# TensorE's wait for a gathered row moved from the transfer to VectorE's count

## What was changed

For a row that is split by columns TensorE waits until VectorE has added its half, and no longer for the transfer itself. GpSimd, before it gathers into a slot, waits for TensorE's count alone where TensorE read the row before; where only VectorE read it, for VectorE's count as it was.

```diff
@@ -2674,10 +2674,10 @@
             if GATHER_END <= m < GATHER_END + U_RING:
                 pool.wait_ge(s_dot, S0 + DOTS[GATHER_END] - U_RING + m - GATHER_END + 1)
             elif before >= AHEAD_ROWS:
-                if by_vector(before):
-                    pool.wait_ge(s_vsum, S0 + VECTOR_SUMS[before] + 1)
                 if by_tensor(before):
                     pool.wait_ge(s_sum, S0 + TENSOR_SUMS[before] + 1)
+                else:
+                    pool.wait_ge(s_vsum, S0 + VECTOR_SUMS[before] + 1)
             arrived, slot, _ = v_slot(m)
             pool.indirect_dma_start(slot[:], None, io["peer_v"][0],
                                     bass.IndirectOffsetOnAxis(ap=rows_of(m), axis=0)).then_inc(arrived, 16)
@@ -2902,7 +2902,11 @@
                 for h in range(2):
                     pe.matmul(acc[0:SAM, h, :], twins[:], tile_sum[:, h * BANK:(h + 1) * BANK], start=False, stop=False, skip_group_check=True)
             pe.wait_ge(s_diag, S0 + k + 1)
-            slot = row_in(pe, m)
+            if by_columns(m):
+                pe.wait_ge(s_vsum, S0 + VECTOR_SUMS[m] + 1)
+                slot = v_slot(m)[1]
+            else:
+                slot = row_in(pe, m)
             for h in (1,) if by_columns(m) else range(2):
                 ins = pe.matmul(banks_of(t)[0:rows, h, :], diag[k % DIAGS][:, 0:rows], slot[:, h * BANK:(h + 1) * BANK],
                                 start=(m == first_of(t)), stop=(m == last_of(t)), skip_group_check=True)
```

## The computation

```python
idx = jnp.take_along_axis(cidx, pos, axis=-1)
g = jax.nn.softmax(top, axis=-1).astype(xb.dtype)
ue = u[idx]
ve = v[idx]
act = jax.nn.gelu(jnp.einsum('bd,bhkd->bhk', xb, ue), approximate=False)
return jnp.einsum('bhk,bhkd->bd', g * act, ve)
```

## The kernel as it stood

| | us |
|---|---|
| median of 3 runs (lowest, highest) | 3645.22 (3641.21, 3652.84) |
| the profiled execution, its own time | 3644.32 |
| its span in the profile | 3642.5 |
| TensorE busy | 3358.2 (92%) |
| VectorE busy | 2936.4 (81%) |
| GpSimd busy | 2097.5 (58%) |
| ScalarE busy | 1510.6 (41%) |

### Its profile

How to read it: one execution, slowest core, us unless ns; L and a number is a source line. 1 busy time by engine, 2 the same in 40 slices (tenths; PEclk the granted TensorE clock), 3 DMA queues, 4 the chain that set the end, 5 groups by cost and what they waited for, 6 DMA issues and landing times. The chain is left out here.

```text
span 3642.5 us, 46234 instructions
## 1 busy us (share of the span) xinstructions
PE 3358.2 (92%) x13366; PEld 2202.2 (60%) x13366; DVE 2936.4 (81%) x6932; ACT 1510.6 (41%) x3205; POOL 2097.5 (58%) x1831
## 2 busy tenths in 40 slices
PE   8999899989999987988699999999978799999987
PEld 7787655444444545666588888788854355655622
DVE  5499764277987977999988889888889899997765
ACT  5225575122442222333344454444534344544432
POOL 6221144055655655777766667666665566666675
PEclk9999999999999998999799999999988899999999
DMA  6415664698999998999999999999999999999999
GB/s 214 131 36 150 142 173 144 202 382 306 374 343 381 354 351 333 371 376 380 394 403 403 380 407 402 399 403 399 394 393 385 362 410 407 397 393 409 379 409 373
DMA packets 443320, 1224.46 MB, mean 336 GB/s; under 512 B 65250, under 2 KB 153478, under 8 KB 442047
## 3 DMA queue, kind: packets, MB, share of 16 engines
q0 software_dynamic: 239616, 872.52, 61.7%
q1 hardware_dynamic: 177162, 313.45, 24.8%
q10 hardware_dynamic: 26293, 35.54, 2.9%
HBM read 1129.03 MB, written 92.31 MB: 335 GB/s over the span
## 5 line engine op out<-in xcount | busy, mean ns | idle before, releaser
L2682 POOL DMA_INDIRECT late_v_rows<-in_peer_v,late_kept_idx x573 | 544.3, 950 | 213.7 <-issue 133.6
L2669 POOL DMA_INDIRECT late_u_rows<-in_peer_u,late_kept_idx x320 | 491.2, 1535 | 266.9 <-DVE late_dots L3275 214.0
L3275 DVE CUSTOM_DVE_ANT_0 late_u_rows<-late_u_rows,open_rows_ps 128x1024 f32<-128x1024 f32 x432 | 521.7, 1208 | 11.1 <-DMA late_u_rows<-in_peer_u,late_expert_idx 10.7
L3310 DVE SCALAR_TENSOR_TENSOR late_x<-late_v_rows,late_weights,late_x 128x1024 f32<-128x1024 f32 x368 | 470.7, 1279 | 0.0
L2824 PE MATMUL open_q_and_scores_ps<-table_h_T_upper,table_u_T_upper 128*128 128x512 f32 x1024 | 424.3, 414 | 0.0
L2824 PE MATMUL open_q_and_scores_ps<-table_h_T_lower,table_u_T_upper 128*128 128x512 f32 x1024 | 402.6, 393 | 0.0
L2824 PE MATMUL open_q_and_scores_ps<-table_h_T_upper,table_u_T_lower 128*128 128x512 f32 x1024 | 401.5, 392 | 0.0
L2682 POOL DMA_INDIRECT late_u_rows<-in_peer_v,late_kept_idx x259 | 243.5, 940 | 121.1 <-issue 32.4
L1844 POOL DMA_INDIRECT open_u_rows<-in_peer_u,late_expert_idx x115 | 161.6, 1405 | 259.4 <-DVE late_dots L2284 133.1
L3020 ACT ACTIVATE table_u_T_upper<-open_h_T_ps 128x512 fp32r<-128x512 f32 x256 | 152.4, 595 | 231.2 <-PE open_h_T_ps L2802 226.6
L3024 ACT ACTIVATE table_u_T_lower<-open_h_T_ps 128x512 fp32r<-128x512 f32 x256 | 153.2, 598 | 225.4 <-PE open_h_T_ps L2808 224.4
(11 more groups left out here) (475 smaller groups left out, 7975.8 us busy)
## 6 DMA issues: line engine op xcount, KB each, us to landing
table_u_block<-in_peer_u SPq DMA_DIRECT2D x128, 512.0 KB, 7.6
scr_scores<-table_scores SPq DMA_DIRECT2D x32, 1024.0 KB, 15.8
open_weight_columns<-in_w_in SPq DMA_DIRECT2D x64, 256.0 KB, 6.1
table_first_scores<-scr_scores SPq DMA_DIRECT2D x4, 4096.0 KB, 15.9
table_second_scores<-scr_scores SPq DMA_DIRECT2D x4, 4096.0 KB, 16.1
front_w_raw<-in_w_in SPq DMA_DIRECT2D x48, 256.0 KB, 4.8
scr_m<-open_gated SPq DMA_DIRECT2D x42, 256.0 KB, 6.0
late_v_rows<-in_peer_v,late_kept_idx POOLq DMA_INDIRECT x573, 9.9
```

The lines of the kernel that those rows point to most:

```text
L2669: pool.indirect_dma_start(u[k % U_RING][:], None, io["peer_u"][0], bass.IndirectOffsetOnAxis(ap=rows_of(n), axis=0)).then_inc(s_u[k % U_RI ...
L2682: pool.indirect_dma_start(slot[:], None, io["peer_v"][0], bass.IndirectOffsetOnAxis(ap=rows_of(m), axis=0)).then_inc(arrived, 16)
L3275: dve.tensor_tensor_reduce(u[k % U_RING][:], u[k % U_RING][:], h2_rows, 1.0, 0.0, ALU.mult, ALU.add, dots[:, n % COLS:n % COLS + 1]).then_ ...
L3310: dve.scalar_tensor_tensor(rows[:], slot[:], weight_of(m), rows[:], ALU.mult, ALU.add).then_inc(s_vsum, 1)
```

## Timing with the edit

The edit cost 1.2% of the run time.

The changed kernel took 3688.47 us (median of 8 runs, 3683.22 to 3697.84) against 3645.73 us before (8 runs, 3637.11 to 3652.84): 1.0119 of before, 95% interval 1.0104 to 1.0134, slower by 43 us.

What follows compares the result with a forecast made beforehand. In the four tabled tiles the prediction saw three limits taking turns: full transfers, full TensorE, or TensorE and VectorE both full. It summed 3645.2 + 0.75 (last row) + 2 (coupling) = 3648 us, range 3637 to 3665 us.

Steps and rivals of the forecast that it cites:

- GpSimd's saved wait: Tabled tiles: one of GpSimd's two waits per row goes; its 1.24 us is already under the transfer's 1.28 us, so nothing gained.
- The last row: End of the kernel: TensorE starts the last row only after VectorE's 0.76 us, wholly on the path: +0.75 us.
- the ring of 14 slots: Tabled tiles: slots come free up to about 1.1 us later; where transfers or TensorE limit, the 14-row ring takes that up.
- the coupling of the two engines: Stretches where TensorE and VectorE are both full: ordering TensorE behind VectorE was put at 2 us, an estimate.
- TensorE's own wait for VectorE: Tabled tiles: TensorE gets one wait in place of another, its 1.10 us of work on a row unchanged.
- The way to a slower end: TensorE, held back, delivers picks late and VectorE waits; 0.2 us more for each of 128 picks loses about 26 us: 3672 us.
- the chance given to slower: Whole kernel: chance 0.26 that the change makes it slower by over 0.3%.

## Review

### Why the prediction was wrong

**The main cause.** The change makes TensorE's sum of a row wait for VectorE's sum of it. While the rows of one tile are added, TensorE also makes the picks for the next tile: a batch is eight matmuls that bring out table scores for four rows, and VectorE's masks then take the dot products out of them. VectorE, in its own order, comes to some of its sums only after the masks of a batch, and it waits for TensorE to make that batch. So TensorE waits for VectorE, which waits for TensorE. A turn of this cycle in the third of the four tabled tiles is 0.22 us of spreading keys, 1.80 us of picks, 0.02 + 0.08 + 0.20 + 0.89 us until the masks are done, 0.68 + 0.14 us for VectorE's sum and 1.98 us for two rows on TensorE: 6.01 us, where TensorE's own work took 5.45 us (5.12 and 4.59 us where the batch has three rows). That is about 0.55 us for each of 32 batches; if all ran like these, 17.6 of the 18.8 us that the tile lost. VectorE's waits for picks grew from 27.3 to 67.5 us, by 40.2 us, and the three tiles with picks took 40.2 us longer together; tile by tile the two differ (8.9, 9.6 and 21.6 us of waits, 11.2, 10.2 and 18.8 us of time), so that the totals are equal is in part chance. With TensorE one program step later, and every row still ordered, the loss went (3650.2 us, 1.0008 of before) and each of the three tiles was within 0.4 us of its old length. With the order only in the last tile, which has no picks beside its sums and is limited by the transfers, there was no loss either (3644.7 us, 1.0002).

**GpSimd's saved wait was put at nothing: right.** With GpSimd's two waits put back and the order kept, the kernel was as slow (3694.6 us, 1.0129 of before, against 1.0119 for the whole change).

**The last row was put at 0.75 us: right.** TensorE started it 0.90 us after VectorE and not 0.05 us after, which makes 0.85 us.

**That the ring of 14 slots takes up a later release: right, as far as it goes.** The prediction said that slots of the gathers come free later, and that this costs nothing where transfers or TensorE limit. Freeing each slot a whole row later, with the two engines independent, made 0.9991 of before (3644.2 us). The Trainium skill, Perfetto Trace Analysis, section Optimization Strategy, says that the same gap repeated on the engine that should be saturated can mean too few buffers. Here such a gap (0.30 us before TensorE's rows, turn after turn) was not of that kind: it ended with VectorE's sum, slots freed later cost nothing in the kernel before, and another order of the same instructions removed the loss.

**The step that failed: the coupling of the two engines was put at 2 us, and only where both were full.** It was 40.2 us, and largest in the third tile, where TensorE was full and VectorE was busy for 37 of 50 us. For such stretches the prediction asked only whether the slots would come free in time, and put TensorE's own wait for VectorE at nothing, saying only that one wait takes the place of another. TensorE comes to row m at step m + 12 of its program, VectorE at step m + 11 of its own. So the first two rows that TensorE adds after a batch of picks come before the masks of that batch in VectorE's order, but the third comes behind them. VectorE's idle time was no reserve: in the third tile before the change it was idle for 41.5 of 173.5 us, and 26.0 us of that were the wait for picks, which lies ahead of the sum that TensorE now wanted.

**The way to a slower end was named rightly and priced too low.** It said that TensorE, held back, would deliver its picks late and VectorE would wait for them: that is what happened. At a guessed 0.2 us for each of 128 batches it came to 26 us, 3672 us, which was left outside the stated range (it ended at 3665 us). Only 96 batches run beside ordered rows, and they lost 40.2 / 96 = 0.42 us each. That the turn is too long could have been read before. In the trace of the kernel before, keys and picks take 0.22 + 1.79 us, VectorE comes to its sum 1.12 us after the picks (3371.51 to 3372.63), the sum takes 0.75 us and two rows of TensorE 1.72 us: 5.60 us, with nothing for the hand-over between the engines, and already more than 5.45 us. The other 0.41 us of the measured turn are mostly that hand-over (0.14 us) and the 0.26 us more that two rows take on the chain behind a stop of TensorE. That sum was not made, and the chance given to slower, 0.26, was too small.

### What to carry to other kernels

A wait that is added between two engines is priced by the cycle that it may close: look for a wait in the other direction, follow both programs in their order from one to the other, and add up one turn; if it is longer than the fullest engine's own work for that turn, each turn costs the difference (here 0.55 us in the third tile). Idle time of the engine waited for is no reserve if it lies in a wait for the first one. Where such an order is wanted, issue the work that the other engine needs ahead of the wait: here one program step was enough.

### What the runs showed of the hardware

A stop on TensorE cost nearly twice the gap that the profile shows. In a turn of four rows of the third tile the gap was 0.29 to 0.30 us, but the turn was 0.56 us longer (6.01 against 5.45 us). The timeline of the kernel after gives the starts:

```profile
3369.63 1.90 PE L2911 MATMUL open_rows_ps<-late_v_rows,table_diag 128*128 128x512 f32 x4
...
3371.82 1.98 PE L2911 MATMUL open_rows_ps<-late_v_rows,table_diag 128*128 128x512 f32 x4 [0.29 <-DVE open_rows_ps L3308]
...
3373.64 0.39 PE L2865 MATMUL open_h_T_ps<-table_keys,table_identity 128*128 128x128 bf16 x4
```

In an unbroken stream two rows take 3.44 / 2 = 1.72 us. The two rows before the stop took 2.19 us until the next row started (3369.63 to 3371.82), 0.47 us more. The gap is counted from the end that the profile gives to the last matmul, and in a stream these overlap: one matmul is 0.59 us long, and one starts every 0.43 us. So 0.16 us of overlap is lost besides the gap of 0.29 us, and the two make nearly all of the 0.47 us. The two rows after the stop took 1.82 us until the next instruction started (3371.82 to 3373.64), 0.10 us more. Their first weights were loaded at their own start (3371.78 us), and not while the matmul before was running, as in the stream (before the change, for instance, at 3366.33 us, within eight matmuls from 3365.88 to 3369.49 us); that this is what takes the 0.10 us is argued, not shown.

So the busy share hides about half of the loss: from 3410 to 3460 us TensorE's busy time fell by 5% (50.00 to 47.35 us), its matmuls by 9% (188 to 172), and the whole third tile took 192.3 us for the rows of 173.5 us. The Trainium skill, Perfetto Trace Analysis, says in its opening note that matmul busy time is a bad measure of how near a kernel is to its limit, since matmuls are pipelined; these numbers agree.
